# Residual tiles in pairs within queries 2 to 9, and narrower waits ahead of the first expert units

**Profiler page.** The page is one execution under the profiler, slowest core; times in us unless marked ns, Lnnn a source line. Parts: engine busy times, 40 slices in busy tenths (PEclk is TensorE's granted clock), DMA queues, the critical chain, the costliest instruction groups (busy, mean ns, idle before and its releaser), DMA issues.

```text
span 2359.1 us, 47622 instructions
## 1 busy us (share of the span) xinstructions
PE 2323.9 (99%) x17515; PEld 2315.4 (98%) x17515; DVE 1405.9 (60%) x2337; ACT 880.4 (37%) x1079; POOL 1727.4 (73%) x711
## 2 busy tenths in 40 slices
PE   8999999999999999999999999999999999999996
PEld 8999999999999999999999999999999999999996
DVE  2875464465459973565555650657665777666656
ACT  4434453344544443333333333333333333333333
POOL 6875667777667777676767667787777777777775
PEclk9999999999999999999999999999999999999998
DMA  6553436654445555666666667866666666666552
GB/s 232 167 199 124 154 128 209 207 181 152 150 141 186 185 182 193 200 213 214 214 213 206 207 208 239 276 222 209 206 207 220 216 217 201 207 205 217 190 169 103
DMA packets 137081, 458.18 MB, mean 194 GB/s; under 512 B 13840, under 2 KB 32528, under 8 KB 136464
## 3 DMA queue, kind: packets, MB, share of 16 engines
q1 hardware_dynamic: 112752, 416.36, 54.7%
q10 hardware_dynamic: 24264, 40.93, 4.7%
HBM read 416.35 MB, written 43.28 MB: 195 GB/s over the span
## 4 chain that ended last, share of the span: by engine, by line
PE 98%; DVE 1%; ACT 0%; DMA 0%; issue 0%; SPq 0%; DVEq 0%; ACTq 0%
PE ps L1279 31%; PE ps L1280 31%; PE ps L1285 31%; PE ps L1565 1%; PE ps L1325 1%; PE ps L1511 0%; PE ps L1492 0%; PE ps L516 0%; DMA raw<-in_w_in 0%; PE ps L1417 0%; DVE R L480 0%; PE ps L1400 0%; PE ps L1428 0%; PE ps L1366 0%; ACT w_hi L627 0%
## 5 line engine op out<-in xcount | busy, mean ns | idle before, releaser
L600 POOL TENSOR_TENSOR w_lo<-raw,w_hi 128x1024 fp32r<-128x1024 f32 x700 | 1717.6, 2476 | 613.2 <-ACT w_hi L627 605.5
L627 ACT ACTIVATE w_hi<-raw 128x1024 fp32r<-128x1024 f32 x696 | 698.5, 1052 | 701.9 <-PE ps L1285 665.2
L1279 PE MATMUL ps<-a_hi,w_hi 128*128 128x288 f32 x3104 | 841.2, 297 | 5.4 <-issue 4.8
L1280 PE MATMUL ps<-a_lo,w_hi 128*128 128x288 f32 x3104 | 839.3, 297 | 0.0
L1279 PE MATMUL ps<-b_hi,w_hi 128*128 128x288 f32 (+1 forms) x2432 | 654.1, 296 | 0.4 <-ACT w_hi L627 0.4
L1280 PE MATMUL ps<-b_lo,w_hi 128*128 128x288 f32 (+1 forms) x2432 | 651.9, 294 | 0.0
L1279 PEld LDWEIGHTS ps<-a_hi,w_hi 128*128 128x128 f32 x3104 | 586.0, 189 | 7.9 <-issue 7.0
L1280 PEld LDWEIGHTS ps<-a_lo,w_hi 128*128 128x128 f32 x3104 | 585.9, 189 | 0.1
L1280 PEld LDWEIGHTS ps<-b_lo,w_hi 128*128 128x128 f32 x2432 | 458.2, 188 | 0.1
L1279 PEld LDWEIGHTS ps<-b_hi,w_hi 128*128 128x128 f32 x2432 | 456.7, 188 | 0.9 <-issue 0.8
L1285 PE MATMUL ps<-a_hi,w_lo 128*128 128x288 f32 x3104 | 440.9, 294 | 0.0
(11 more groups left out here) (195 smaller groups left out, 1204.9 us busy)
## 6 DMA issues: line engine op xcount, KB each, us to landing
raw<-in_peer_u SPq DMA_DIRECT2D x256, 512.0 KB, 4.4
raw<-in_peer_v SPq DMA_DIRECT2D x256, 512.0 KB, 4.1
raw<-in_w_in SPq DMA_DIRECT2D x104, 512.0 KB, 4.1
gelu_scratch<-F ACTq DMA_DIRECT2D x32, 576.0 KB, 5.6
gate_scratch<-g_stage ACTq DMA_DIRECT2D x36, 512.0 KB, 5.9
F<-gelu_scratch SPq DMA_DIRECT2D x32, 576.0 KB, 5.8
raw<-in_w_out SPq DMA_DIRECT2D x32, 512.0 KB, 3.8
raw<-in_w_query SPq DMA_DIRECT2D x32, 512.0 KB, 3.9
```

The lines of the kernel that those rows point to most:

```text
L600: pool.tensor_tensor(wl[:, j, s], raw[:, j, s], wh[:, j, s].bitcast(F32), ALU.subtract).then_inc(lo_ready, 1)
L627: act.activation(wh[:, k, s], raw[:, k, s], ACT.Copy).then_inc(hi_ready, 1)
L1279: pe.matmul(out, w, mh(k), start=(n == 0), stop=False)
L1280: pe.matmul(out, w, ml(k), start=False, stop=False)
```

**Old kernel.**

| what | us |
|---|---|
| time before, median of 3 runs | 2361.52 (2360.99 to 2361.74) |
| profiled execution, its own time | 2360.93 |
| its span in the profile | 2359.1 |
| TensorE matmul busy | 2323.9 (99%) |
| GpSimd busy | 1727.4 (73%) |
| VectorE busy | 1405.9 (60%) |
| ScalarE busy | 880.4 (37%) |

**Reference program.**

```python
h = _layer_norm(ALPHA * x + tok, ln1_g, ln1_b)           # the normed residual, 288 x 2048
q = (h @ w_query).reshape(n, 8, 2, 128)                   # 16 half-queries of 128 columns
s = einsum('chpe,hpne->chpn', q, sub_keys)                # key scores, 128 keys per half
ts, ti = top_k(s, 16) ; cs, ci = top_k(all 16*16 sums)    # 16 of 16384 experts per head
gate = softmax(cs)
a = einsum('cd,chkd->chk', h, peer_u[idx])
act = gelu(a) * gate
y = _layer_norm(ALPHA * h + einsum('chk,chkd->cd', act, peer_v[idx]), ln2_g, ln2_b)
```

**Modification.** Before, query l made tile l of h, for l from 0 to 15, and every odd query from 3 on the lower part of an earlier pair, with the last pair after query 15. Now query l makes tiles 2(l-2) and 2(l-2)+1, for l from 2 to 9, and query l+1 makes the lower part of that pair. The first two expert units wait for two evictions fewer: the first one's wait goes from `ev_act` 67 to 65, the second one's from 68 to 66. Their banks, 0 and 1, were last used by queries 12 and 13.

```diff
+H_FIRST = 2
+
+def h_pair(l):
+    e = 2 * (l - H_FIRST)
+    return range(e, e + 2) if 0 <= e < D // P else ()
...
@@ ScalarE, ev_query(l)
-                g, b = V("g1")[:, l:l + 1], V("b1")[:, l:l + 1]
-                act.wait_ge(n_aff, l + 1)
-                act.activation(ah[:, l, :], R[:, l, :], ACT.Identity, scale=g, bias=b).then_inc(n_hi, 1)
-                act.wait_ge(n_hi, l + 1)
-                act.activation(R[:, l, :], R[:, l, :], ACT.Identity, scale=g, bias=b).then_inc(n_full, 1)
+                for e in h_pair(l):
+                    g, b = V("g1")[:, e:e + 1], V("b1")[:, e:e + 1]
+                    act.wait_ge(n_aff, e + 1)
+                    act.activation(ah[:, e, :], R[:, e, :], ACT.Identity, scale=g, bias=b).then_inc(n_hi, 1)
+                    act.wait_ge(n_hi, e + 1)
+                    act.activation(R[:, e, :], R[:, e, :], ACT.Identity, scale=g, bias=b).then_inc(n_full, 1)
...
@@ VectorE, for l in range(NHALF)
                 ev_query(l)
-                h_tile(l)
-                if l % 2 and l > 1:
-                    h_low(l - 3)
-            h_low(KT - 2)
+                for e in h_pair(l):
+                    h_tile(e)
+                for e in h_pair(l - 1)[0:1]:
+                    h_low(e)
...
@@ TensorE
-            def u_unit(i, j):
-                unit("peer_u", ev_act, ACT_EV0["peer_u"], i, j, a_op(ah), a_op(al))
+            def u_unit(i, j, back=0):
+
+                unit("peer_u", ev_act, ACT_EV0["peer_u"] - back, i, j, a_op(ah), a_op(al))
 
             for j in range(8):
-                u_unit(0, j)
+                u_unit(0, j, back=2 if j < 2 else 0)
```

**Predicted.** TensorE was taken to bound the kernel, its matmuls being 98% of the chain of waits. Hole 4.7 us plus slow tail 1.6 us made 6.3 us saved: 2355.3 us forecast, range 2354.0 to 2358.0.

**After the run.** Run time stayed within half a per cent, down by 0.27%.

| | before | after |
|---|---|---|
| median, us (9 runs each) | 2361.52 (2359.43 to 2362.26) | 2354.69 (2352.96 to 2354.87) |
| ratio after to before | | 0.9973, interval 0.9964 to 0.9981 |
| span of the profiled execution, us | 2359.1 | 2353.1 |
| from the key scores of query 13 to those of query 14, us | 13.60 | 7.05 |

A forecast was written before the change was run, and what follows sets the result against it.

The forecast's parts named there:

- the idle time: Between the last key scores and the first expert matmul, TensorE's wait for the last low half goes: 4.7 us gained.
- slow tail: First fifteen expert matmuls, 3.6 us from 666.69 to 670.29, run at full speed without idling first: 1.6 us gained.
- No new wait: Second expert unit's upper weights start near 665.5 us without the tile work before them; TensorE wants them near 669.
- The load of VectorE: In queries 2 to 9 VectorE gains about 0.9 us; under 40% busy in queries of about 7.3 us, it has room.
- The strongest way to slower: ScalarE's extra 1.26 us delays the next weights in eight queries: 10 us against 6.3, 2365.3 us; slower by over 0.2%: 0.04.

**Why the prediction was right, and where a size was off.**

**The cause.** The kernel became 6.83 us faster (2361.52 to 2354.69 us) because TensorE no longer waits, between the last query and the first expert unit, for the low half of the last two residual tiles. The stage from the key scores of query 13 to those of query 14, with the first expert unit between them, went from 13.60 to 7.05 us, a gain of 6.55. Moving the tiles alone, without the narrower wait, gave the same 7.05; the narrower wait alone left 13.53. With the same pairs put into queries 7 to 14 the stage took 11.18, and TensorE started 0.10 us after the later low half. So it is the moment at which the last low half ends that counts. The forecast, 6.3 us, was added up from the idle time and a slow tail behind it (from 2361.52 that makes 2355.2, where 2355.3 was written). The medians give 6.83 and the two profiled executions 6.06 (2360.93 and 2354.87), so an agreement to half a microsecond is no more than their spread allows; the stage is the better measure.

**The idle time: forecast 4.7 us, found 5.0.** The profile gives the first expert matmul 4.76 us of idle time before the change. Counted from the start of the key scores, that matmul moved from 5.58 to 0.57 us, which is 5.01. The difference is an overlap that the forecast left out: the six key scores are recorded as 0.82 us long, and without the wait the next matmul starts 0.25 us before that record ends.

**The slow tail: forecast 1.6 us, found 1.5.** The prediction counted on the first fifteen matmuls behind the idle time running at full speed without it. They took 3.60 us before and take 2.10 now. That the tail belongs to the idle time was only argued ahead of the result. With 32 other matmuls in the hole, and everything else as before, the first unit ran at the full spacing of 0.13 us, the mean granted clock of the window 660 to 670 us was 1.00 of 2.4 GHz, and the stage took 12.05 us. With the hole left empty the spacing was 0.24 us (1.2 GHz), the mean clock 0.84 before the change, and the stage 1.48 to 1.55 us longer. "TensorE: Matmul & The Clock Gate" of the Trainium skill, under "What's actually happening", says that "the default state is throttled, and activity releases the throttle"; the traces agree, with 0.24 us a matmul behind the hole and 0.13 behind the fillers.

**No new wait: right.** The second expert unit's upper weights were forecast to start near 665.5 us and to be wanted near 669; they start at 665.73, end at 667.74, and the unit starts at 668.96. The narrower wait was listed with the change but given no price, rightly: after the change the eviction of query 14 ends at 657.30 us, and the first unit begins at 661.90.

**The load of VectorE: mis-sized.** The prediction said that VectorE gains "about 0.9 us" in each of queries 2 to 9. From query 3 on it is occupied about 2.9 us longer. Its idle time behind a query, ahead of the next copy of key scores, was 3.63 or 4.61 us by turns, 4.12 in the mean, and is 1.26 behind queries 3 to 9 now (3.76 behind query 2, which makes no low half yet). A query itself takes 7.1 us and not "about 7.3". Rows of one such query after the change, VectorE and GpSimd, from the timeline (start, duration, engine, line, work, [idle before <-releaser]):

```profile
591.43 4.76 POOL L608 TENSOR_TENSOR w_lo<-raw,w_hi 128x1024 fp32r<-128x1024 f32 x2 [2.35 <-ACT w_hi L635]
...
593.38 0.45 DVE L1078 TENSOR_TENSOR R<-R,ps 128x288 f32<-128x288 f32 x1
...
593.86 0.45 DVE L1079 TENSOR_TENSOR R<-R,ps 128x288 f32<-128x288 f32 x1
...
594.23 2.58 DVE L1084 TENSOR_TENSOR a_lo<-R,a_hi 128x576 fp32r<-128x576 f32 x1
...
598.08 0.55 DVE L1060 COPY F<-ps 96x384 f32<-96x384 f32 x1 [1.27 <-PE ps L1520]
```

The low half (`a_lo`) takes 2.58 us here; it took 0.75 where GpSimd stood still, and 1.07 in the median before the change. GpSimd's row is two subtractions, the second from 593.78 to 596.19. The low half starts within the second and ends 0.62 us behind it, as if it had waited for it (last section). Three parts make the 2.9: the second tile 0.9, a low half in every query and not every other (half of 1.07), and 1.5 for the longer low half. This cost nothing, since 1.26 us were left over and TensorE stayed busy (40.00 us of the 40 from 600 to 640); the forecast that both engines have room held with a smaller margin than was stated: VectorE went from 15.37 to 26.07 us of the 40 from 600 to 640 us.

**The strongest way to slower** was that ScalarE's extra 1.26 us would delay the weights in eight queries. It did not occur: behind the tile work of each of those queries the next pair of weight activations still starts after idle time, released by TensorE, 0.77 us of it behind query 2 and 1.45 behind the seven others (2.63 before the change):

```profile
590.30 2.01 ACT L635 ACTIVATE w_hi<-raw 128x1024 fp32r<-128x1024 f32 x2 [1.45 <-PE ps L1294]
...
597.42 2.01 ACT L635 ACTIVATE w_hi<-raw 128x1024 fp32r<-128x1024 f32 x2 [1.45 <-PE ps L1294]
```

**What to carry to other kernels.**

Where a busy engine changes from one stage to the next, look for the work that the new stage needs and that is spread evenly to the end of the old one; if the helpers have room, finishing it a few steps earlier takes the wait away without removing any work. Price a TensorE hole with what follows it: here 4.76 us of idle time cost 6.5, and 2.46 us cost 4.1. When a wait is labelled "issue", put the ends of the other engines' work beside the start: in the four kernels here that waited for the last low half, it ended 0.10 us before the first matmul, and moving its end moved that start.

**What the runs showed of the hardware.**

**VectorE behind GpSimd.** A VectorE subtraction of two SBUF operands (128x576, the low half) took 0.75 us where GpSimd stood still, and longer where it began within a GpSimd subtraction: 1.07 us (begun at 578.91 us, before the change), 1.92 (at 628.15, after it) and 2.58 (at 594.23, after it). Each of these ended about 0.6 us behind the GpSimd subtraction in which it began, while VectorE's work with a PSUM operand (128x288) took 0.45 us in either case. It goes both ways: GpSimd's next subtraction behind the low half of 628.15 us took 2.91 us and not 2.41, so that its pair took 5.27 us and not 4.77. The Trainium skill's page "SBUF — State Buffer", under "SBUF: two separate sides", calls the port pair of the two engines "an exclusive lock, not a bandwidth split"; the 0.6 us from the end of GpSimd's work to the end of VectorE's agree with that.

**A clock that falls under a busy TensorE.** At 195 to 205 us, in the attention of the sample tokens, TensorE shows no idle time (the ends of matmuls in the record are modelled), and yet its granted clock falls, by an amount that changes from execution to execution. From 193 us on it ran two groups of sixteen matmuls of 32 columns each; the first took 1.97 us in both kernels below, the second already 3.62 us in one and still 1.97 in the other. The windows (stretch, length, busy time of PE, PEld, DVE, ACT and POOL, clock, DMA share, GB/s) of the kernel before, and then of the kernel with the narrower wait alone:

```profile
195.00:200.00 5.00, 5.00 (x23) 4.63 (x23) 0.00 (x0) 0.67 (x3) 3.90 (x2) 0.57 0.55 189
200.00:205.00 5.00, 5.00 (x31) 5.00 (x30) 3.26 (x10) 0.18 (x1) 0.00 (x0) 0.75 0.31 105
```

```profile
195.00:200.00 5.00, 5.00 (x31) 4.63 (x31) 1.22 (x4) 0.99 (x3) 4.03 (x2) 0.79 0.57 188
200.00:205.00 5.00, 5.00 (x34) 5.00 (x34) 2.04 (x7) 0.00 (x0) 0.00 (x0) 0.86 0.33 108
```

The key scores of query 13 then lie at 661.11 and 659.66 us. The profile after the full change is like the first (0.69 and 0.63), those of the other three experiments like the second. Over the 10 us the mean clock is 0.66 in the first two and 0.83 in the other four, which by estimate is 1.7 us of full speed (0.17 of 10 us). So some 1.5 us is no part of any change here; why it falls one way or the other was not tried. In the single runs too a longer time goes with a lower mean clock (after the change 0.996 at 2353.0 us and 0.995 at 2354.5 to 2354.9), but that it is lost at this place in each of them is not shown, as only one execution of each kernel was profiled.
